# Write-backs of weight tiles issued by ScalarE instead of SyncE in a hybrid decoder layer on eight cores

## The diff under test

ScalarE issues the write-back, at the same place of the plan, with the same wait for the tile's arrival and the same semaphore at its end. SyncE keeps the reloads, the loads of x, the transposing transfers and the stores.

```diff
@@ scalar_program, for piece in plan
                         line.wait_ge(*ev(b, *key))
                         act(out=rstd, in_=rstd, func=AF.Exp, scale=-0.5).then_inc(sems[c], 1)
+                elif kind == "wb":
+                    j = key[0]
+                    m, t = wseq[j]
+                    _, a, b = W_TILES[m][t]
+                    line.wait_ge(*w_here(j))
+                    eng.dma_start(out=scr_d[:, scr_off[wseq[j]]:scr_off[wseq[j]] + a * b], in_=wsl[j % NW][:, 0:a * b]).then_inc(s_wb[j % NW], 16)
                 elif kind == "norm_b":
@@ sync_program, for piece in plan
                     k = key[0]
                     eng.dma_start(out=nw3[:, k, :], in_=nw_d[:, k, :]).then_inc(setup["nw%d" % k], 16)
-                elif kind == "wb":
-                    j = key[0]
-                    m, t = wseq[j]
-                    _, a, b = W_TILES[m][t]
-                    line.wait_ge(*w_here(j))
-                    eng.dma_start(out=scr_d[:, scr_off[wseq[j]]:scr_off[wseq[j]] + a * b], in_=wsl[j % NW][:, 0:a * b]).then_inc(s_wb[j % NW], 16)
                 elif kind == "kk" and not turned_by_pe(key[0]):
```

## The program it belongs to

```python
D_MODEL = 1024; BATCH = 8; SEQ = 4096; DEPTH = 1; D_FF = 2816; CONV_W = 3

h = x
u = rmsnorm(h, norm_mix_w)
proj = u @ w_in                                   # 1024 x 2816
hq, hf, hi, hg, att = split(proj)
f = lb + (1 - lb) * sigmoid(hf)
o_hg = hgrn2_chunkwise(hq * DK**-0.5, 1 - f, hi, log(f))   # 4 heads, linear recurrence
o_hg = rmsnorm(o_hg, hg_norm_w) * silu(hg)
o_att = sliding_window_attention_with_sinks(split(att + b_attn))   # 8 heads, window 128
h = h + concat([o_hg, o_att]) @ w_out
v = rmsnorm(h, norm_ffn_w)
gate = causal_depthwise_conv(v @ w_gate, conv_w, conv_b)   # 3 taps along the sequence
h = h + (silu(gate) * (v @ w_up)) @ w_down
return rmsnorm(h, final_norm_w)
```

## Where the time went without the edit

| | |
|---|---|
| time, median of 2 runs | 1599.02 us (1597.33 to 1600.72) |
| profiled execution | 1611.57 us, span 1609.9 us on the slowest core |
| PE busy | 1504.5 us, 93% |
| DVE busy | 920.6 us, 57% |
| ACT busy | 733.3 us, 46% |
| POOL busy | 329.1 us, 20% |
| HBM read, written | 293.20 MB, 39.85 MB |

### One profiled run, no edit

One profiled execution on the slowest core, in us unless ns is written; L12 is line 12 of the kernel. 1 busy time (PEld: TensorE's weight loads), 2 busy tenths in 40 slices (PEclk: granted clock), 3 DMA queues, 4 the chain that ended last, 5 costly groups with the idle time before them and its releaser, 6 DMA issues.

```text
span 1609.9 us, 27271 instructions; the slowest of 8 cores (1579.9 to 1609.9 us)
## 1 busy us (share of the span) xinstructions
PE 1504.5 (93%) x8374; PEld 709.8 (44%) x8374; DVE 920.6 (57%) x1530; ACT 733.3 (46%) x1312; POOL 329.1 (20%) x690
## 2 busy tenths in 40 slices
PE   5768989999989999999999999999999999899998
PEld 2333434444445444454444444454444444444443
DVE  2554754535656465664667566664657656564652
ACT  5533454433464344653455444643456434544321
POOL 2103610113400153002510034001420035000420
PEclk9979997888999999999999999999999999999999
DMA  9994964999655996368746684457645585457656
GB/s 196 221 214 64 184 185 72 200 232 212 182 112 157 259 260 185 109 189 265 216 136 190 183 272 140 146 168 243 211 145 151 171 283 159 126 162 223 186 161 238
DMA packets 104412, 298.12 MB, mean 185 GB/s; under 512 B 30928, under 2 KB 31056, under 8 KB 104272
## 3 DMA queue, kind: packets, MB, share of 16 engines
q1 hardware_dynamic: 92464, 254.44, 51.1%
q0 software_dynamic: 11808, 41.95, 17.2%
HBM read 293.20 MB, written 39.85 MB: 207 GB/s over the span
## 4 chain that ended last, share of the span: by engine, by line
PE 84%; DMA 6%; DVE 5%; issue 3%; ACT 2%; POOL 0%; SPq 0%; DVEq 0%; ACTq 0%; POOLq 0%
PE ps L735 38%; PE ps L715 17%; PE ps L608 12%; PE ps L724 6%; PE ps L623 4%; DMA wscr<-wsl 2%; DMA wsl<-w_in 2%; PE ps L598 2%; PE ps L673 1%; DMA wsl<-wscr 1%; PE ps L685 1%; DVE R L916 1%; PE ps L654 1%; DMA xt<-x 1%; DVE oatt L973 1%
## 5 line engine op out<-in xcount | busy, mean ns | idle before, releaser
L735 PE MATMUL ps<-vT,wsl 128*128 128x512 bf16 x2816 | 628.3, 385 | 2.5 <-ACT vT L782 1.5
L735 PEld LDWEIGHTS ps<-vT,wsl 128*128 128x128 bf16 x2816 | 277.1, 99 | 339.8 <-issue 45.3
L715 PE MATMUL ps<-wsl,actT 128*128 128x512 bf16 x1408 | 334.5, 386 | 3.1 <-DMA wsl<-wscr 2.4
L608 PE MATMUL ps<-uT,wsl 128*128 128x512 bf16 x1088 | 251.9, 390 | 13.9 <-DMA wsl<-w_in 6.6
L1021 DVE SCALAR_TENSOR_TENSOR R<-R,csts 128x512 f32<-128x512 f32 x176 | 132.3, 752 | 216.7 <-POOL R L1108 216.3
L873 ACT ACTIVATE R<-ps 128x512 f32<-128x512 f32 x176 | 105.5, 599 | 283.0 <-PE ps L735 282.5
L715 PEld LDWEIGHTS ps<-wsl,actT 128*128 128x128 bf16 x1408 | 134.8, 99 | 160.9 <-issue 34.9
L1105 POOL COPY carry<-R 128x2 f32<-128x2 f32 x176 | 60.5, 344 | 642.4 <-ACT R L873 638.3
L608 PEld LDWEIGHTS ps<-uT,wsl 128*128 128x128 bf16 x1088 | 106.2, 100 | 148.3 <-issue 34.4
L1108 POOL TENSOR_SCALAR R<-R,csts 128x512 f32<-128x512 f32 x176 | 153.1, 870 | 0.5 <-issue 0.3
L1023 DVE SCALAR_TENSOR_TENSOR R<-R,csts 128x512 f32<-128x512 f32 x176 | 132.2, 751 | 18.7 <-DVE R L1021 0.5
(11 more groups left out here) (122 smaller groups left out, 1420.4 us busy)
## 6 DMA issues: line engine op xcount, KB each, us to landing
wsl<-wscr SPq DMA_DIRECT2D x350, 512.0 KB, 5.2
wscr<-wsl SPq DMA_DIRECT2D x43, 512.0 KB, 10.6
xt<-x SPq DMA_DIRECT2D x32, 512.0 KB, 8.4
wsl<-w_up POOLq DMA_DIRECT2D x32, 512.0 KB, 9.6
out<-xt SPq DMA_DIRECT2D x32, 512.0 KB, 6.7
wsl<-w_down POOLq DMA_DIRECT2D x20, 512.0 KB, 9.6
wsl<-wscr SPq DMA_DIRECT2D x28, 256.0 KB, 3.7
wsl<-w_in POOLq DMA_DIRECT2D x11, 512.0 KB, 21.9
```

Source lines behind the costliest of these rows:

```text
L608: ins = mm(ps[bank[piece][0]][:, 0:T], lhsT=wtile(w)[:, kc, m * P:(m + 1) * P], rhs=uT[:, kc, :], start=(kc == 0), stop=(kc == KC - 1))
L715: ins = mm(ps[si][:, 0:512], lhsT=actT[:, c, s * P:(s + 1) * P], rhs=wtile(w)[:, fc, :], start=(ti == DOWN_ORDER[0] and fc == 0), stop=(ti ...
L735: ins = mm(ps[bank[piece][half]][:, 0:T], lhsT=wtile(w + half)[:, kc, m * P:(m + 1) * P], rhs=vT[:, kc, :], start=(kc == 0), stop=(kc == K ...
```

## Expected

TensorE was taken to bound the whole run (84% of the chain), transfers only the first 60 us. 1599 us plus 4 us of delay at the start plus 1 us of ScalarE issue gave 1604 us, between 1597 and 1612.

## Timing with the edit

Run time went up by 0.99%.

The changed kernel took 1615.3 us, the median of 11 runs (1611.84 to 1618.98), beside 1599.87 us before. The ratio is 1.0099, with a 95% interval of 1.0083 to 1.0115: about 16 us, or 1%, slower. The forecast 1604 us, and its range up to 1612 us, were too low. (Now and then a whole die of the eight-core chip runs disturbed at a lower clock; the ratios here leave such runs out, and that is why ratios are given rather than medians for the experiments.)

What follows compares the result with a forecast made beforehand.

Steps and rivals of the forecast that it cites:

- Gate tiles get the same delay, but seven slots cover it: nothing to 3 us: Stage 0's gate tiles: their write-backs also begin later, but the seven slots absorb it, costing nothing to 3 us.
- 4 us at the start: First 60 us: the first write-back ends 2 to 8 us later, delaying casts, taken as 4 us of TensorE delay.
- the first casts share the engines with fewer write-backs until then: At the start, the first seven casts compete with fewer write-backs, an offset allowed for in taking 4 us of delay.
- Removed: SyncE no longer stands at 45 waits. That buys nearly nothing: SyncE's order: the reloads behind those waits mostly start at 193.6 us or later and wait for TensorE anyway.
- ScalarE's issue cost: On ScalarE: 45 transfers at 0.32 us make 14 us of its time, of which some 1 us reaches the end.
- A queue of its own gives or takes about nothing: Write-backs in a separate queue beside the reloads: about no gain or loss.
- The strongest way to a slower kernel: Eleven gate write-backs, begun at use, free slots too late; TensorE waits 3 us per cast: 33 us more, 1637 us.
- A loss of over 2%: Whole run: the outcome that the kernel becomes slower by over 2%, given a chance of 0.03.

## Review

### Why the prediction was wrong

The outcome was about 16 us slower (ratio 1.0099, 1.0083 to 1.0115), where 1604 us, 5 us slower, was forecast. The main cause is the moment at which the write-backs of the gate tiles (of `w_gate`, used in the gated MLP) begin: the MLP of stage 0 became 11.4 us longer. The second is that SyncE, set free, loads the x of stage 1 (and a norm weight) into the full DMA engines of the start, 100 us earlier than before: the MLP began 4.6 us late. With ScalarE still issuing all 45 write-backs in its own queue, but the gate tiles' ones earlier in its order and those loads held back, the kernel took 1.0011 (0.9995 to 1.0028) of the time before: both causes together are the whole loss, to within what the interval leaves.

- **"Gate tiles get the same delay, but seven slots cover it: nothing to 3 us" was the step that failed.** It measured 11.4 us, the time by which the MLP of stage 0 became longer. With only the 11 gate write-backs given to ScalarE the kernel took 1.0099 of the time before, and that MLP lasted 91.0 instead of 80.3 us. The weight tiles pass through seven slots in SBUF, gate and up tiles in turn; seven slots are three and a half pairs of tiles, and a pair is used for 6.9 us (32 matmuls at 216 ns from start to start: 48 of them take 10.52 us, 8 take 1.89 us). SyncE used to begin the write-backs of the first eight gate tiles before TensorE came to them (at 72 to 180 us on core 3, the fifth at 153 us for a use from 165 us), so that the slot was free when TensorE left it, and no cast of that MLP waited for a write-back. ScalarE reaches the same instruction only as TensorE comes to the tile. On the slowest core of the changed kernel such a write-back was begun at 157.29 us, TensorE was through with its tile at 163.0 us, and GpSimd's cast into the slot left at 168.94 us: 11.7 us behind the issue and 5.9 us behind TensorE. What slots cover is time between the cast and the use; this moved the cast itself, for three casts on core 3.
- **What the forecast didn't follow is what stands behind the wait.** GpSimd waits at the cast in program order, and its tap of the convolution is behind it. VectorE waits for that tap, and behind its own taps stands the product that empties a PSUM bank of an earlier chunk, with its Silu long done. On the slowest core the wait of 6.70 us went on as 6.84 us to VectorE and 3.93 us to TensorE. Moving GpSimd's casts behind three chunks of convolution took that chain away and gained nothing (ratio 1.0117): TensorE then waited 9.5 us in that MLP for the tiles of `w_up` (slowest core). That edit also delays casts that were in time, so how the 11.4 us divide between the two ways is open.
- **The stops cost more than their length.** On core 3 the MLP grew by 13.8 us, 9.9 in stops and 3.9 in slower matmuls. On core 1 the granted clock was 1.00 in the 4 us in which the stop began, TensorE was busy for 0.25 of the next 4 us, and for the 4 us behind it the granted clock was 0.63, with 13 matmuls instead of 20 or 21. The trace has these rows (window, length, TensorE busy and matmuls, ..., granted clock):

```profile
162.00:166.00 4.00, 4.00 (x21) 1.77 (x19) 2.45 (x4) 1.78 (x3) 0.25 (x1) 1.00 1.00 209
166.00:170.00 4.00, 3.82 (x18) 1.56 (x16) 0.00 (x0) 0.60 (x1) 1.06 (x2) 1.00 0.96 223
170.00:174.00 4.00, 0.25 (x1) 0.14 (x2) 2.50 (x4) 0.85 (x2) 3.73 (x8) 0.94 1.02 158
174.00:178.00 4.00, 4.00 (x13) 1.51 (x12) 1.69 (x3) 0.90 (x2) 0.24 (x1) 0.63 1.08 136
178.00:182.00 4.00, 4.00 (x20) 1.77 (x19) 2.26 (x4) 1.21 (x2) 3.44 (x7) 1.00 0.96 203
```

  A granted clock of 0.63 over 4 us is part of the stretch at the lower level, 1.2 GHz, and the rest at 2.4 GHz; after it the clock is full again. The Trainium skill, TensorE: Matmul & The Clock Gate, Part 1, names the same two levels and says that an idle stretch drops the engine to the lower one; the trace agrees.
- **"4 us at the start" had about the right size (4.6 us) by luck, as the reason was wrong.** It was put down to the write-backs of `w_in` beginning later. With those alone given to ScalarE the kernel took 1.0014 (0.9995 to 1.0033) and the MLP began at 134.2 us, as before (134.5 us), although they began at the late moment. With SyncE issuing them at ScalarE's moment it began at 134.7 us. The prediction's own remark, that the first casts share the engines with fewer write-backs until then, was larger than it allowed: with those write-backs alone late, the casts moved 4.24 MB in the first 50 us of core 3 instead of 4.03 MB.
- **"Removed: SyncE no longer stands at 45 waits. That buys nearly nothing" looked at the reloads only, and put the loads of x at nothing.** The x loads behind those waits were the thing released: from 106 us to 5.8 us, 2.5 MB with the norm weight. Of the two x is what counts: with the `w_in` write-backs alone given to ScalarE the norm weight was early as well, and the start was not late. A wait in an in-order engine had served as a timer that nobody wrote down. Holding the loads back to 115 us, on top of the moved gate write-backs, brought the start from 139.9 to 133.0 us and the ratio from 1.0059 to 1.0011.
- **ScalarE's issue cost was of no account that shows, as forecast.** 45 issues of 0.33 us are 15 us of the engine; 1 us was allowed. With all 45 on ScalarE, the gate tiles' ones earlier and SyncE's loads held back, the kernel took 1.0011 (0.9995 to 1.0028) of the time before, and ScalarE's share of the chain was 2% in the changed kernel as before.
- **"A queue of its own gives or takes about nothing" held too.** Write-backs kept in SyncE's queue and begun at ScalarE's moment made the MLP longer still (98.2 us, ratio 1.0185), so a second queue isn't needed for the loss; and with the second queue, the gate write-backs earlier and the loads held back there is none. The Trainium skill, DMA: Bandwidth & Descriptors, section "Issuing engines are not separate DMA queues", says that transfers begun by different engines run on the same 16 DMA engines and interleave, and that issuing from several only saves the sequencer's time. The runs agree as far as they go: the loss came and went with the moment at which transfers were begun, in either queue; that it was larger from SyncE's is not explained.
- **The strongest way to a slower kernel was the right mechanism,** gate slots freed too late, forecast at 33 us for 3 us on each of 11 casts. It came to three stops of 2.5 to 3.8 us on core 3 and slower matmuls behind them, 13.8 us there and 11.4 us in the median of the cores, a third of what was forecast. A loss of over 2% was given 3 chances in 100, and nothing between 3 and 33 us was priced.

What stays open: why the write-backs at ScalarE's moment are costlier from SyncE than from ScalarE; how the 11.4 us divide between blocked convolution and late tiles; whether the early loads would delay the start by themselves, with the `w_in` write-backs at their old moment; and 3.4 us of the kernel with the gate write-backs moved alone (ratio 1.0059), which the begin and the length of the MLP don't explain and which may be noise.

### What to carry to other kernels

When a transfer moves from one in-order engine to another, look for two moments. The first is when the new engine reaches it: the operand's arrival may be its only true condition, but an engine that keeps pace with TensorE begins it only at the tile's first use, and a chain "write-back lands, slot is free, cast begins" pays for that, here 11.4 us. The second is what the old engine does next: loads without a wait of their own run ahead as far as its order lets them, here into the full first 50 us, for 4.6 us. Both were mended here by placing, with the new engine kept.

### What the runs showed of the hardware that was not expected

- Less work in flight was worth as much as an early write-back: with the `w_in` write-backs alone given to ScalarE, the first began at 26.8 us instead of 20.0 us and delayed nothing (MLP of stage 0 at 134.2 against 134.5 us), and the casts moved 4.24 MB in the first 50 us of core 3 instead of 4.03 MB.
- Loads of 2.5 MB put into the first 50 us, where the DMA engines are over 90% busy anyway, took from the casts although the total rate rose. With all write-backs on ScalarE and the gate tiles' ones earlier, the casts moved 3.77 MB on core 3 with these loads in the start and 4.24 MB with them held back; the total rate was 234 against 192 GB/s, and the MLP of stage 0 began at 139.9 against 133.0 us.
- A stop of 3.93 us of TensorE was followed by a stretch of 4 us at a granted clock of 0.63. Over the MLP of core 3 the same matmuls took 3.9 us longer, at a granted clock of 0.94 instead of 0.97, beside 9.9 us of stops.
- An engine's order passed a wait on to work that had all its operands: VectorE's product at 172.92 us was ready to run from 164.7 us on and stood behind a tap that waited 6.84 us for GpSimd.
